# Key pages turned by VectorE in 32 x 32 blocks and scored between the q/k/v tiles

## What was changed

Key pages are no longer turned by TensorE. VectorE transposes a whole block of 8 pages in place, 128 x 4096, in one instruction that turns each 32 x 32 piece by itself. In the result a partition holds one of 32 head columns for one of four quarters of a page's tokens. The queries are therefore laid out block-diagonally (`q_block`: each quarter's partitions times its own 4 tokens, zero elsewhere), so that 16 products of 256 columns, four side by side, score a block (`key_scores`). ScalarE copies the 128 x 256 scores out of PSUM (`keys_taken`), and after each four blocks 32 products of 128 columns with a matrix of ones and zeros bring the rows into the order of the softmax (`keys_folded`); ScalarE copies these logits out (`logits_taken`).

There is no key stage any more. The 16 blocks stand between the q/k/v tiles 2 to 11 by the table `KEYS_IN`, one or two in a tile, and the eight later modulation blocks in the tiles 4 to 11. The sample tile is now the first (`SPQ = 0`), so that its queries are there early. The ring's order changes with it: tiles 2 to 4 have three slots for keys and modulation blocks, the slots of the q weights and later of the k weights come free on the way. Value blocks keep their five slots and their order.

Other edits: the tiles use two PSUM banks in turn in place of four; ScalarE takes the square root (`deviations`) and VectorE a reciprocal where GpSimd took a power; ScalarE copies the turned q and k tiles and issues the stores of k and v; GpSimd's loads of the prompt's bias come between the later key blocks; a clear of 128 x 3072, one small load and the sample's 24 query copies (`sample_queries`, of which 16 are new) are added.

```diff
-        SLOT_ORDER = [0, 1, 2, 3, 4, 5, 0] + [1, 2, 3, 1, 2, 3, 1, 2] + [3, 4, 1, 2, 0] * 6 + [3, 4] + [1, 2, 0, 5, 3, 4] * 3
+        SLOT_ORDER = ([3, 1, 2, 0, 4, 5, 3] + [1, 2, 0] * 2 + [4, 1, 2, 0] * 3 + [5, 4, 1, 2, 0, 5] + [4, 1, 2, 0, 3] * 3 + [4]
+                      + [1, 2, 0, 5, 3, 4] * 3)
...
-        ADA += [modulation_block(i) for i in range(FIRST_ADA, 12)]
         PAGED = {}
-        for what in ("k", "v"):
-            for i in range(DEC_B * PAGES // 8):
-                used = (s("page_tr"), 8 * i + 8) if what == "k" else (s("pv_s"), i + 1)
-                PAGED[(what, i)] = add_block((what, i), PAGES // 4, used)
+        KEYS_IN = {2: (0, 1), 3: (1, 3), 4: (3, 5), 5: (5, 6), 6: (6, 8), 7: (8, 10), 8: (10, 11), 9: (11, 13), 10: (13, 15), 11: (15, 16)}
+        for n in range(13):
+            for i in range(*KEYS_IN.get(n, (0, 0))):
+                PAGED[("k", i)] = add_block(("k", i), PAGES // 4, (s("page_sc"), i + 1))
+            if FIRST_ADA <= n < 12:
+                ADA.append(modulation_block(n))
+        for i in range(DEC_B * PAGES // 8):
+            PAGED[("v", i)] = add_block(("v", i), PAGES // 4, (s("pv_s"), i + 1))
...
-        kpage = grid(ring[:, SPARE, :], 8)
+        xflat = hx[:, 1, :]
+        q_block = xflat[:, 0:2048].rearrange("p (s o g m) -> p s o g m", s=4, o=2, g=8)
+        q_row = xflat[:, 2048:3072].rearrange("p (a b c) -> p a b c", a=PAIRS, b=DEC_B)
+        key_rows, key_fold = grid(xflat[:, 3072:4096], 4), xflat[:, 4096:4096 + P]
-        SPQ = PT
+        SPQ = 0
...
+        def keys_in(n):
+            return range(*KEYS_IN.get(n, (0, 0)))
+
+        def folds_in(n):
+
+            return [k // 4 for k in keys_in(n - 1) if k % 4 == 3]
+
+        def key_sequence(k):
+            return 4 * (k // 8) + k % 4
+
+        def ada_in(n):
+            return n if FIRST_ADA <= n < 12 else None
...
+            for i in range(KEY_BLOCKS):
                 half_pages("k", i)
+                if i >= 8:
+                    a = i - 8
+                    src = bass.AP(tensor=bias_dram.tensor, offset=P - 1 - COPIES * a, ap=[[TAB - 1, COPIES], [COPIES * TAB, AH], [1, 2 * P]])
+                    pool.dma_start(near[COPIES * a:COPIES * a + COPIES], src).then_inc(s("near_in"), 16)
+            for i in range(KEY_BLOCKS):
...
-            for n in range(QKV_TILES):
+            def keys_taken(k):
+                act.wait_ge(s("page_sc"), k + 1)
+                if k >= 4:
+                    act.wait_ge(s("fold_ps"), k // 4)
+                act.activation(key_rows[:, k % 4, :], ps[:, 2, 0:256], ACT.Copy).then_inc(s("key_rows"), 1)
+
...
+            def deviations(m):
+                T = normed_rows(m)
+                c = 16 * (m % 2)
+                act.wait_ge(s("qk_var"), m + 1)
+                act.activation(st[T, c + 8:c + 16], st[T, c:c + 8], ACT.Sqrt).then_inc(s("qk_rstd"), 1)
...
-            for pg in range(KEY_PAGES):
-                act.wait_ge(s("page_tr"), pg + 1)
-                if pg >= 8:
-                    act.wait_ge(s("page_sc"), pg // 4 - 1)
-                act.activation(kpage[:, pg % 8, :], ps[:, pg % 3, :], ACT.Copy).then_inc(s("page_T"), 1)
-                if pg == 4 * EXP_AT + 3:
+            for n in range(QKV_TILES):
+                projected(n)
+                if 1 <= n <= NORMED:
+                    turned_rows(n - 1)
+                for f in folds_in(n):
+                    logits_taken(f)
+                for k in keys_in(n)[0:1]:
+                    keys_taken(k)
+                if n < NORMED:
+                    deviations(n)
+                for k in keys_in(n)[1:]:
+                    keys_taken(k)
+                if n == 9:
                     exponent(0)
...
+            def keys_turned(k):
+
+                n = PAGED[("k", k)]
+                if k % 8 < 4:
+                    if k >= 8:
+                        dve.wait_ge(s("page_sc"), k - 3)
+                    t0 = DEC_T * key_sequence(k)
+                    for o in range(2):
+                        full = [P, 8, 4, DEC_T]
+                        dve.tensor_tensor(q_block[:, k % 4, o, :, 16 * o:16 * o + 16].rearrange("p g (i t) -> p g i t", i=4),
+                                          bc(q_dense[:, o, :, t0:t0 + DEC_T].unsqueeze(2), full),
+                                          bc(const("quadrant").unsqueeze(1).unsqueeze(3), full), ALU.mult)
+                landed(dve, n)
+                dve.transpose(slot(n), slot(n)).then_inc(s("page_tr"), 1)
+
...
+            def sample_queries():
+                dve.wait_ge(s("qk_T"), 1)
+                for a in range(PAIRS):
+                    for odd in range(2):
+                        rows = slice(64 * odd, 64 * odd + 64)
+                        c = 8 * a + 4 * odd
+                        dve.tensor_copy(q_row[rows, a, :, c:c + DEC_T], by_sequence(qT[rows, a, sample]))
+                for i in range(4):
+                    for odd in range(2):
+                        for d in range(2):
+                            rows = slice(64 * odd + 32 * d, 64 * odd + 32 * d + 32)
+                            last = dve.tensor_copy(q_dense[32 * i:32 * i + 32, odd, d::2, :], qT[rows, :, sample])
...
-            for n in range(QUADS // 4):
-                dve.wait_ge(s("page_sc"), 4 * n + 4)
-                dve.tensor_copy(logits[n // 4][:, 512 * (n % 4):512 * (n % 4) + 512], ps[:, 4 + n % 2, :]).then_inc(s("sc_taken"), 1)
-                if n == 5:
+            dve.wait_ge(s("bias_out"), 16)
+            for n in range(QKV_TILES):
+                if ada_in(n - 1) is not None:
+                    mod_taken(n - 1)
+                for k in keys_in(n)[0:1]:
+                    keys_turned(k)
+                if n < NORMED:
+                    variances(n)
+                for k in keys_in(n)[1:]:
+                    keys_turned(k)
+                if n < NORMED:
+                    normed(n)
+                if n == 1:
+                    sample_queries()
+                if n == 2:
+                    own_logits()
+                if n == 8:
+                    softmax_max(0)
+                if n == 10:
                     softmax_norm(0)
...
+            def key_scores(k):
+                n = PAGED[("k", k)]
+                keys = grid(slot(n), 8)
+                pe.wait_ge(s("page_tr"), k + 1)
+                if k:
+                    pe.wait_ge(s("key_rows"), k)
+                for o in range(2):
+                    for d in range(2):
+                        for a in range(PAIRS):
+                            at = 32 * (4 * a + 2 * o + d)
+                            last = mm(ps[32 * a:32 * a + 32, 2, 0:256], q_block[:, k % 4, o, 2 * a + d, :], keys[:, :, at:at + 32], o + d == 0, o + d == 2,
+                                      skip_group_check=True)
+                last.then_inc(s("page_sc"), 1)
+
+            def keys_folded(f):
+
+                pe.wait_ge(s("key_rows"), 4 * f + 4)
+                if f:
+                    pe.wait_ge(s("sc_taken"), 2 * f)
+                else:
+                    pe.wait_ge(*after("own_taken"))
+                    pe.wait_ge(s("key_fold_in"), 16)
+                for x in range(2):
+                    out = ps[:, (3, 7)[x], :].rearrange("p (g i b) -> p i g b", g=4, i=4)
+                    for i in range(4):
+                        for j in range(4):
+                            last = mm(out[32 * j:32 * j + 32, i], key_fold[:, 32 * i:32 * i + 32], key_rows[:, j, P * x:P * x + P], True, True,
+                                      skip_group_check=True)
+                last.then_inc(s("fold_ps"), 1)
+
+            for n in range(QKV_TILES):
+                projected(n)
+                if 1 <= n <= NORMED:
+                    normed_turned(n - 1)
+                if n == 2:
+                    own_scores()
+                for f in folds_in(n):
+                    keys_folded(f)
+                if ada_in(n - 1) is not None:
+                    mod_turned(n - 1)
+                for k in keys_in(n):
+                    key_scores(k)
+                if ada_in(n) is not None:
+                    ada(n)
...
-            for quad in range(QUADS + 1):
-                if quad < QUADS:
-                    for pg in range(4 * quad, 4 * quad + 4):
-                        n = PAGED[("k", pg // 8)]
-                        landed(pe, n)
-                        if pg >= 3:
-                            pe.wait_ge(s("page_T"), pg - 2)
-                        for a in range(PAIRS):
```

More of the change, by code:

```diff
@@ L1077, in _ @@
-            dve.wait_ge(s("gains_in"), 16 * 11)
-            dve.wait_ge(s("mod_tr"), len(ADA) // 4)
-            link(dve.memset(q_row.rearrange("p a b c -> p (a b c)"), 0.0))
-            for a in range(PAIRS):
-                for odd in range(2):
-                    rows = slice(64 * odd, 64 * odd + 64)
-                    c = 8 * a + 4 * odd
```

(19 more changed lines are left out.)

257 lines of the change are left out of this document (111 added, 146 removed).

## What the kernel has to compute

```python
q_a, k_a, v_a, q_g, k_g, v_g, og_g, gk_lr, gate_a, gate_b = jnp.split(h @ w_in, _in_offsets(), axis=-1)
q_a = rms_norm(q_a.reshape(b, t, A_HEADS, A_HEAD_DIM), q_norm_g)
k_a = rms_norm(k_a.reshape(b, t, A_HEADS, A_HEAD_DIM), k_norm_g)
...
mod = jax.nn.silu(c) @ w_ada + b_ada
...
logit_sel = jnp.einsum('hqd,hqnkd->hqnk', q_c, k_sel, preferred_element_type=jnp.float32) * scale + bias_sel
...
p = jax.nn.softmax(logits, axis=-1)
```

## Where the time went without the edit

| | us |
|---|---|
| median of 3 runs | 1446.38 |
| lowest and highest of them | 1441.79, 1453.94 |
| the profiled execution | 1453.05 |
| span of its instructions | 1451.3 |

### One profiled run, no edit

The page is one execution under the profiler, slowest core; times in us unless marked ns, Lnnn a source line. Parts: engine busy times, 40 slices in busy tenths (PEclk is TensorE's granted clock), DMA queues, the critical chain, the costliest instruction groups (busy, mean ns, idle before and its releaser), DMA issues.

```text
span 1451.3 us, 19693 instructions
## 1 busy us (share of the span) xinstructions
PE 1316.0 (91%) x7561; PEld 766.3 (53%) x7561; DVE 334.3 (23%) x822; ACT 283.7 (20%) x600; POOL 208.2 (14%) x298
## 2 busy tenths in 40 slices
PE   4899999899999999999999999799788788788886
PEld 2334787354667676778888855533233323233342
DVE  2333020664233324230000022621101101101114
ACT  3100467332323233210000012200000000000002
POOL 1224333321011102020000000101100101100000
PEclk9999999997999999999999999799999989999999
DMA  9958999966825244331310461699999999999984
GB/s 358 390 216 208 328 360 316 317 247 216 252 59 153 51 118 111 99 88 51 109 58 0 164 228 29 206 373 403 424 425 423 425 424 420 424 425 418 425 338 189
DMA packets 115473, 372.66 MB, mean 257 GB/s; under 512 B 10932, under 2 KB 56389, under 8 KB 95934
## 3 DMA queue, kind: packets, MB, share of 16 engines
q1 hardware_dynamic: 93664, 308.96, 55.6%
q0 software_dynamic: 19936, 57.72, 12.1%
q10 hardware_dynamic: 1790, 4.87, 1.1%
HBM read 359.22 MB, written 22.36 MB: 263 GB/s over the span
## 4 chain that ended last, share of the span: by engine, by line
PE 71%; DMA 22%; DVE 3%; ACT 2%; issue 1%; SPq 0%; POOL 0%; POOLq 0%; ACTq 0%; DVEq 0%
PE ps L1551 64%; DMA ring<-in_w_exp_up 18%; PE ps L1562 7%; DMA ring<-in_w_ada 1%; DMA work<-in_x_prompt 1%; DVE work L1245 1%; DMA h_rows<-ring 1%; DVE work L1540 0%; SPq L442 0%; DVE work L1545 0%; ACT hx L683 0%; DMA work<-expert_rows 0%; DMA work<-h_rows,idx 0%; DVE work L1507 0%; ACT work L714 0%
## 5 line engine op out<-in xcount | busy, mean ns | idle before, releaser
L1551 PE MATMUL ps<-ring,work 128*64 128x512 f32 (+3 forms) x2880 | 476.7, 499 | 72.1 <-DMA ring<-in_w_exp_up 49.6
L1551 PEld LDWEIGHTS ps<-ring,work 128*64 128x64 f32 (+2 forms) x2880 | 177.6, 131 | 329.6 <-issue 254.3
L1551 PE MATMUL ps<-ring,hx 128*128 128x256 f32 (+3 forms) x880 | 221.0, 444 | 1.8 <-DMA ring<-in_w_in 1.8
L1551 PE MATMUL ps<-hx,ring 128*128 128x272 f32 x768 | 179.1, 393 | 0.6 <-DVE work L1245 0.6
L1551 PEld LDWEIGHTS ps<-ring,hx 128*128 128x128 f32 (+1 forms) x880 | 136.2, 175 | 78.0 <-issue 62.9
L1551 PEld LDWEIGHTS ps<-hx,ring 128*128 128x128 f32 x768 | 145.2, 190 | 31.2 <-DVE work L1245 1.1
L1551 PE MATMUL ps<-work 32*128 32x256 f32 (+12 forms) x914 | 115.3, 358 | 13.3 <-DVE work L1000 5.6
L1551 PE MATMUL ps<-work,ring 128*128 128x272 f32 (+2 forms) x464 | 97.7, 369 | 0.7 <-ACT ring L890 0.7
L928 ACT ACTIVATE work<-ps 128x256 f32<-128x256 f32 x32 | 12.3, 384 | 433.9 <-PE ps L1551 433.9
L1562 PE MATMUL ps<-cst,ring 128*128 128x128 f32 x632 | 89.8, 285 | 7.2 <-DVE ring L1164 2.7
L1551 PEld LDWEIGHTS ps<-work,ring 128*128 128x128 f32 (+1 forms) x464 | 81.4, 188 | 18.6 <-issue 2.7
(11 more groups left out here) (291 smaller groups left out, 785.5 us busy)
## 6 DMA issues: line engine op xcount, KB each, us to landing
ring<-in_w_exp_down SPq DMA_DIRECT2D x32, 2048.0 KB, 22.5
ring<-in_w_exp_gate SPq DMA_DIRECT2D x31, 2048.0 KB, 17.9
ring<-in_w_exp_up SPq DMA_DIRECT2D x31, 2048.0 KB, 22.4
ring<-in_w_ada SPq DMA_DIRECT2D x12, 2048.0 KB, 18.4
ring<-in_cache_k SPq DMA_DIRECT2D x64, 256.0 KB, 5.0
ring<-in_cache_k POOLq DMA_DIRECT2D x64, 256.0 KB, 5.5
ring<-in_cache_v SPq DMA_DIRECT2D x64, 256.0 KB, 4.8
ring<-in_cache_v POOLq DMA_DIRECT2D x64, 256.0 KB, 5.1
```

The source lines that it names most:

```text
L1551: return pe.matmul(out, lhsT, rhs, start=start, stop=stop, **k)
```

## On the chip

Change in run time: -0.59%.

| | before | after |
|---|---|---|
| median of 20 runs, us | 1448.6 | 1440.14 |
| lowest and highest | 1438.88, 1460.34 | 1437.4, 1443.76 |
| span of the profiled execution | 1451.3 | 1439.7 |
| first product of the q/k/v tiles | 39.81 | 54.28 |
| first turn of the prompt stage | 257.34 | 251.92 |

The ratio is 0.9941, interval 0.9922 to 0.9961: faster by 0.6%, which is inside the forecast's "within 1%". In a second comparison the changed kernel stood at 0.9932 (0.9903 to 0.9962) with 1439.32. The 20 executions of the kernel before fall into two groups, eight from 1438.88 to 1442.87 and ten from 1450.36 to 1460.34, while those of the changed kernel form one, and both profiles of the kernel before (1453.05 and 1452.00) are of the upper group, so the spans before and after differ by more than the medians do; against the lower group, 1441.3 in the mean, the changed kernel gains about 1 us.

The account below looks back on a forecast made before the run. TensorE was taken to set the pace: start 55.2 plus work 156.9, waits 31.7 and lost clock 13.6 ends the stage at 257.4, 0.1 later; 1453.05 + 0.1 - 6.7 gives 1446, no change, range 1428 to 1482.

Parts of the forecast that it names:

- start of tile 0: First q/k/v product, now the sample tile's, waits for its weights and starts at 55.2, 15.4 later than before.
- TensorE's work at full clock: TensorE's products, turns, modulation blocks, scorings and folds from tile 0 to the prompt stage: 156.9 us without any wait.
- clock lost: Eight TensorE stalls of about 2 us or more each cost 1.7 us more through a lowered clock: 13.6.
- K0: First key block, tile 2: TensorE waits 7.5 us in two pieces for queries and transposition from VectorE.
- K2: Key block second in its tile: its transposition stands behind the tile's sum and masks on VectorE; TensorE idles 4.2 us.
- K14: Key block in tile 10: TensorE idles 3.5 us because ScalarE's exponent and copies stand ahead of its scores.
- K11: Key block in tile 9: its transposition stands behind scalings, `softmax_max(0)` and masks on VectorE; TensorE idles 6.7 us.
- transposition rivals: VectorE's block transposition fast, 2.56 us: kernel 1429, chance 0.10; or slow, up to 9.2 us: 1484, chance 0.20.
- the eight forecast places: TensorE's predicted waits before scoring eight of the 16 key blocks, written K plus number from 0: 31.7 us in sum.
- the rival that it stays up: TensorE's clock does not fall behind the stalls, so the 13.6 us is gone: kernel 1433, chance 0.15.
- The rival of about 3 us a stall: TensorE's clock loses about 3 us at each of eight stalls, 1.5 more each: kernel 1458, chance 0.15.
- several us of slack: Page loads into the ring's slots, three and more in use, come early enough despite late scores; costed at nothing.

Follow-up runs that it names:

- moved modulation block: Changed kernel with the modulation block of tile 4 placed in tile 1, ahead of a wait; ratio to the kernel before 0.9895.
- short transposition: Changed kernel with only 32 of a block's 4096 columns transposed by VectorE; ratio to the kernel before 0.9847.
- moved softmax: Changed kernel with `softmax_max(0)` moved from tile 8 to the end of tile 9 in VectorE's program; ratio to the kernel before 0.9907.
- filled waits: Changed kernel with idle identity products on TensorE in five waits for VectorE, nothing else changed; ratio to the kernel before 0.9894.

## Review

### Why the forecast held, step by step

The forecast of no change, 1446 in a range from 1428 to 1482, was right; the time came 5.9 lower, and 8.5 under the median of 20 before. Its mechanism held, waits and lost clock eating what TensorE saved, but the closeness of the sum is partly luck: work forecast 8.0 too large stands against a slow start and small waits that were not in it. By its terms, in us:

| term | forecast | measured |
|---|---|---|
| start of tile 0 | 55.2 | 54.28 |
| TensorE's work at full clock | 156.9 | 148.9 |
| waits | 31.7 | 32.4 |
| clock lost | 13.6 | 16.3 |
| first turn of the prompt stage | 257.4 | 251.92 |

The work is summed from the rows above: 13 x 6.97, 9 turns, 8 x 1.83 for modulation blocks, 2 modulation turns, 16 scorings at 1.77 and 4 folds at 1.85 start to start, and the sample's own 1.5; the waits are added up from the timeline; the clock's part is the rest (197.64 - 148.9 - 32.4), with the 2.3 of the slow first two tiles in it, which the forecast had set against today's slow start. Read from the slow rows one by one it is less, 14.8: these 2.3, 1.4 to 1.9 behind each of the waits before K0, K2, K4, K7 and K14, and 4.2 behind K11 and K12; the other 1.5 is in neither term for certain.

- *The transposition, 4.4 from between 2.56 and 9.2*: 4.44. Both transposition rivals fell. The Trainium skill's one element a cycle and lane (Vector Engine (DVE) Microarchitecture Reference, section 3.8, an estimated 4.3) agrees with the sixteen rows.
- *The waits*: the eight forecast places came to 30.0, three others (before K5, K13 and the first turn) to 2.4. K2 4.2 forecast, 4.06 measured; K4 3.6 and 3.67; K11 6.7 and 6.79; K14 3.5 and 3.23. K0 came to 5.6 in two pieces, not 7.5. K7 (3.67, not 2.6) and K9 (2.32, not 1.1) were longer, since no modulation turn stood beside them. K12 (0.69, not 2.5) was shorter only because K11's scoring ran at half clock for 3.64.
- *The work, mis-sized*: "8 modulation turns of 0.98" was wrong. `mod_turned` returns at once for three blocks of four, so there are two in this stretch (180.92 is one): 5.9 too much. Scorings and folds were 3 us too dear together, and the sample's own 1.5 was left out. The term was 8.0 too large, more than the 5.5 by which the stage ended early; waits and clock took 3.4 of it back.
- *The clock*: the rival that it stays up fell. Behind the waits before K0, K2, K4, K7, K11, K12 and K14 stand slow rows as in the earlier trace rows, behind K9's not, and filling five of the waits left only full-speed rows behind them. The rival of about 3 us a stall did not come: one stall cost 1.4 to 1.9. The Trainium skill, TensorE: Matmul & The Clock Gate, "HAM oscillation", has the work behind such waits run throttled every time; the slow rows agree, the fast ones behind K9, and behind K4 with the moved modulation block, do not.
- *The transfers*: "several us of slack" was right for the changed kernel as it stands (VectorE waited 11.0 us for pages in three places, K5, K13 and K15, and TensorE at most 0.66 behind them) and wrong as a picture. I set 296 GB/s of need against the 338 that the loop sustains, as a mean; the windows show 0.38 and then 1.03. The pages are the next bound behind most waits from K4 on, as the short transposition, the moved softmax and the filled waits each show; K14's is the exception.
- *The stage behind*, left unchanged in the forecast, was some 5 us shorter in the profiles, within what it varies between variants.

So the 60 us of TensorE's work did go: about 36 of scorings and folds in place of 99. Of the gain, 14.5 went into the later start (54.28 against 39.81), some 27 into waits (32.4, of which the kernel before had about 5), and 13 into the clock (16.3 against some 3). These are sums over a profile, not separate runs.

### What to carry to other kernels

When work moves from a busy engine to an idle one, write down for each piece what stands ahead of it on the new engine; four of the eight waits (K2, K4, K11, K14) followed from that list within 0.3 us, and the others were off by 1 to 2. Then ask what is late behind each wait, by the queues' share stretch by stretch and not as a mean: a ring whose slots are freed by the late consumer idles the queues early and is short of them later. One at a time, the removed waits gave back most of what they won. To take first the wait that holds the ring is what I would try; the runs here do not show it by itself. And before a difference of 2 us is put down to an edit, look at which row it begins: twice here it began at a row that the edit did not touch.

### What the runs showed of the hardware

- Loading 64 of 128 partitions of each page, half of the bytes, left the queues' share where it was (1.04 at 255 GB/s against 1.03 at 352) and the stage no shorter. Leaving out half of the page loads shortened it by 14.5 us, with the short transposition in both runs compared.
- The same wait can cost the clock or not: 3.67 us before K4 was followed by slow rows in the changed kernel (2.92 and 2.67) and by rows at full speed with the moved modulation block (9.00 for scoring and product); 3.23 us before K14 was followed by a scoring of 2.60 in the changed kernel and of 1.93 with the short transposition (213.41).
- The granted clock of the 90 us behind the first turn was 0.85 in the changed kernel's profile and 0.98 in that of its variant with half the bytes, whose edit touches only the key loads; the part behind the first turn took 1187.8 and 1179.0.
